# Expert weights in two column chunks, a ring of 18 pieces, and four wide experts in place of five

**Trace summary.** The page is one execution under the profiler, slowest core; times in us unless marked ns, Lnnn a source line. Parts: engine busy times, 40 slices in busy tenths (PEclk is TensorE's granted clock), DMA queues, the critical chain, the costliest instruction groups (busy, mean ns, idle before and its releaser), DMA issues.

```text
span 1331.4 us, 21131 instructions
## 1 busy us (share of the span) xinstructions
PE 1253.5 (94%) x8477; PEld 675.0 (51%) x8477; DVE 327.4 (25%) x577; ACT 274.4 (21%) x496; POOL 40.2 (3%) x74
## 2 busy tenths in 40 slices
PE   5999999998997999998899999999989999999994
PEld 4887888886975344342344444434323444443321
DVE  3686555538664000110010011001001001100102
ACT  3475444436541000100000010000000001000101
POOL 2200000003100000000000000000000000000000
PEclk9999999999997999999899999999979999999997
DMA  8527555543384999999999999999999999999993
GB/s 296 178 64 253 202 184 186 184 169 101 136 312 167 350 348 380 394 394 394 394 394 394 393 393 387 352 392 394 394 393 394 393 393 394 382 352 388 393 394 153
DMA packets 189954, 419.74 MB, mean 315 GB/s; under 512 B 12256, under 2 KB 35056, under 8 KB 189856
## 3 DMA queue, kind: packets, MB, share of 16 engines
q1 hardware_dynamic: 187744, 412.07, 83.2%
q0 software_dynamic: 2112, 6.33, 1.5%
HBM read 417.30 MB, written 1.05 MB: 314 GB/s over the span
## 4 chain that ended last, share of the span: by engine, by line
PE 82%; DMA 6%; SPq 6%; ACT 3%; DVE 2%; issue 1%; DVEq 0%; ACTq 0%
PE bank L1864 25%; PE bank L1895 12%; PE bank L1844 9%; PE bank L1478 8%; PE bank L1482 7%; PE bank L1481 7%; PE bank L1879 5%; SPq L567 4%; DMA ring<-in_w_down_e 3%; PE bank L1801 2%; PE bank L1825 2%; DMA ring<-in_w_up_e 2%; SPq L576 1%; DMA raw<-in_w_in 1%; PE bank L1907 1%
## 5 line engine op out<-in xcount | busy, mean ns | idle before, releaser
L1864 PE MATMUL bank<-ring,xT 128*64 128x512 f32 x1792 | 401.4, 600 | 3.3 <-DMA ring<-in_w_up_e 3.2
L1864 PEld LDWEIGHTS bank<-ring,xT 128*64 128x64 f32 x1792 | 124.2, 138 | 255.0 <-issue 246.8
L1895 PE MATMUL bank<-ring,aT_turned 128*64 128x512 f32 x896 | 203.1, 593 | 6.2 <-DMA ring<-in_w_down_e 6.2
L1389 DVE TENSOR_TENSOR acts_main<-sg_main,bank 128x256 f32<-128x256 f32 x56 | 23.6, 422 | 501.6 <-ACT sg_main L956 501.6
L1844 PE MATMUL bank<-ring,xT 128*32 128x256 f32 x2240 | 133.9, 390 | 8.0 <-DMA ring<-in_w_up_e 8.0
L1895 PEld LDWEIGHTS bank<-ring,aT_turned 128*64 128x64 f32 x896 | 63.8, 137 | 136.2 <-issue 128.1
L956 ACT ACTIVATE sg_main<-bank 128x256 f32<-128x256 f32 x56 | 21.5, 384 | 466.4 <-PE bank L1864 466.4
L1844 PEld LDWEIGHTS bank<-ring,xT 128*32 128x32 f32 x2240 | 69.5, 111 | 65.0 <-issue 13.0
L1879 PE MATMUL bank<-ring,aT_turned 128*32 128x256 f32 x1120 | 69.1, 387 | 7.6 <-DMA ring<-in_w_down_e 5.9
L1478 PE MATMUL bank<-hi,eT_hi 128*128 128x512 f32 x176 | 70.4, 400 | 1.7 <-DVE eT_lo L1245 1.7
L1482 PE MATMUL bank<-hi,eT_lo 128*128 128x512 f32 x176 | 68.8, 391 | 0.0
(11 more groups left out here) (231 smaller groups left out, 1310.4 us busy)
## 6 DMA issues: line engine op xcount, KB each, us to landing
ring<-in_w_gate_e SPq DMA_DIRECT2D x224, 512.0 KB, 10.4
ring<-in_w_up_e SPq DMA_DIRECT2D x224, 512.0 KB, 11.5
ring<-in_w_down_e SPq DMA_DIRECT2D x224, 512.0 KB, 10.6
raw<-in_w_gate_d SPq DMA_DIRECT2D x11, 1024.0 KB, 5.2
raw<-in_w_up_d SPq DMA_DIRECT2D x11, 1024.0 KB, 7.8
raw<-in_w_down_d SPq DMA_DIRECT2D x11, 1024.0 KB, 8.0
raw<-in_w_out SPq DMA_DIRECT2D x8, 1024.0 KB, 4.8
raw<-in_w_in SPq DMA_DIRECT2D x8, 960.0 KB, 10.3
```

What stands on the lines that cost most here:

```text
L1864: last = mm(A_MAIN[j * MAIN:(j + 1) * MAIN, :].rearrange("p (a n) -> p a n", a=2), xt[:, k, 0:MAIN], pair[:, :, j * GROW:(j + 1) * GROW], ...
L1895: last = mm(D_MAIN[j * MAIN:(j + 1) * MAIN, :], aT_turned[:, (k % 2) * P + (k // 2) * MAIN:(k % 2) * P + (k // 2 + 1) * MAIN], ring[s][:, ...
```

**Old kernel.**

| what | before |
|---|---|
| median of 3 runs | 1329.07 us (1328.12 to 1330.23) |
| the profiled execution: its time, its span | 1333.19 us, 1331.4 us |
| TensorE matmul busy | 1253.5 us, 94% |
| VectorE, ScalarE busy | 327.4 us, 274.4 us |
| mean granted clock of TensorE | 0.976 |
| moved by DMA | 419.74 MB, mean 315 GB/s |
| of that through the ring | 672 issues of 512 KB, 352.3 MB |

**Reference program.**

```python
def swiglu(h, w_gate, w_up, w_down):
    return (jax.nn.silu(h @ w_gate) * (h @ w_up)) @ w_down

def moe_swiglu(h, w_router, w_gate, w_up, w_down):
    logits = jnp.einsum('bsd,de->bse', h, w_router).astype(jnp.float32)
    top_val, top_idx = lax.top_k(logits, TOP_K)
    gates = jax.nn.softmax(top_val, axis=-1)
    combine = jnp.sum(jax.nn.one_hot(top_idx, N_EXPERTS, dtype=jnp.float32) * gates[..., None],
                      axis=-2).astype(h.dtype)
    out = jnp.zeros_like(h)
    for e in range(N_EXPERTS):
        out = out + combine[..., e:e + 1] * swiglu(h, w_gate[e], w_up[e], w_down[e])
    return out
```

**Patch.** The hidden width is cut into two chunks, of 2048 and 1536 columns. In each all gate rows are loaded and multiplied first, then all up rows; a gate or up piece is 128 rows of one matrix (rows of 8 KB or 6 KB in place of 2 KB), a down piece two blocks of 128 rows as before, now in one issue. The ring has 18 pieces. Four experts are wide in place of five, and wide and narrow visits alternate. The buffers for silu(gate) and the turned products grow and move, and gather, scatter and gates share the PSUM banks of gate.

```diff
@@ -27,13 +27,16 @@
 FC = 256
 KF = FC // P
 DCH = D_FF // FC
-EC = 512
-ECN = D_FFE // EC
+CHUNKS = (2048, 1536)
+ECN = len(CHUNKS)
+assert sum(CHUNKS) == D_FFE
 MAIN, EXTRA = 64, 32
 CAP = MAIN + EXTRA
-WIDE = 5
-TURN_ORDER = (0, 7, 1, 2, 6, 3, 4, 5)
-GROW, GWIDE = EC // 2, EC // 4
+WIDE = 4
+TURN_ORDER = (0, 7, 1, 6, 2, 5, 3, 4)
+DOWN = tuple(f // (2 * P) for f in CHUNKS)
+VISIT = ECN * 2 * KD + sum(DOWN)
+MROW, XROW = CHUNKS[0] // 2, CHUNKS[0] // 4
 HG = 3
 KPOS = 3 * P
 NEG = -3.0e38
...
@@ -144,10 +147,14 @@
 TURNED_HI, TURNED_LO = HI + 5 * SLOT, LO + 5 * SLOT
 
 
-RING_E = (0, 1, 6, 7, 12, 13, 15, 16, 14, 2, 8, 3, 9, 4)
+RING_E = (0, 1, 6, 7, 12, 13, 15, 16, 14, 2, 8, 3, 9, 4, 10, 5, 11, 17)
 NRING = len(RING_E)
-assert 6 * ECN % NRING == 0
...
-                elif q >= 8:
+                elif 8 <= q < 14:
                     sp.wait_ge(piece_used, base + (9, 9, 10, 10, 11, 11)[q - 8])
...
+                elif q == 14:
+                    wait_full(sp, 1, "o11")
+
+            def load_rows(x, e, kind, c):
+                src = {"gate": w_gate_e, "up": w_up_e}[kind]
+                a, n = sum(CHUNKS[0:c]), CHUNKS[c]
+                for k in range(KD):
+                    q = piece_no(x, kind, c, k)
+                    ring_free(x, q)
+                    s = slot_of(x, q)
+                    sp.dma_start(ring[s][:, 0:n], src[0, ts(e, 1), k * P:(k + 1) * P, a:a + n].rearrange("a p n -> p (a n)"))\
+                        .then_inc(weights_loaded[s], 16)
+
+            def load_down(x, e, c):
+                for i in range(DOWN[c]):
+                    q = piece_no(x, "down", c, i)
+                    ring_free(x, q)
+                    s = slot_of(x, q)
+                    first = sum(CHUNKS[0:c]) + 2 * i * P
+                    sp.dma_start(ring[s][:, :].rearrange("p (k n) -> p k n", k=2),
+                                 w_down_e[0, ts(e, 1), first:first + 2 * P, :].rearrange("a (k p) n -> p (a k) n", p=P))\
...
+                load_rows(visit, e_now, "gate", 0)
+                if visit:
+                    load_down(visit - 1, e_last, 1)
+                load_rows(visit, e_now, "up", 0)
+                load_rows(visit, e_now, "gate", 1)
+                load_down(visit, e_now, 0)
+                load_rows(visit, e_now, "up", 1)
+            load_down(EXPERTS - 1, e_now, 1)
...
+            def silu(x, c):
+                w = CHUNKS[c] // 4
+                if wide(x):
+                    m = wide_before(x) * ECN + c
+                    act.wait_ge(extra_full, m * 8 + 4)
+                    activation(acts_extra[:, 0:w], G_EXTRA[:, 0:w], ACT.Silu).then_inc(extra_silu, 1)
+                wait_used(act, x, piece_no(x, "gate", c, KD - 1))
+                activation(acts_main[:, 0:w], G_MAIN[0][:, 0:w], ACT.Silu)
+                activation(acts_main[:, w:2 * w], G_MAIN[1][:, 0:w], ACT.Silu).then_inc(main_silu, 1)
...
+            def gate_up_product(x, c):
+                w = CHUNKS[c] // 4
+                if wide(x):
+                    m = wide_before(x) * ECN + c
+                    dve.wait_ge(extra_silu, m + 1)
+                    dve.wait_ge(extra_full, m * 8 + 8)
+                    V_.tensor_tensor(acts_extra[:, 0:w], acts_extra[:, 0:w], U_EXTRA[:, 0:w], ALU.mult).then_inc(extra_gated, 1)
+                dve.wait_ge(main_silu, chunks_before(x) + c + 1)
+                wait_used(dve, x, piece_no(x, "up", c, KD - 1))
+                V_.tensor_tensor(acts_main[:, 0:w], acts_main[:, 0:w], U_MAIN[0][:, 0:w], ALU.mult)
+                V_.tensor_tensor(acts_main[:, w:2 * w], acts_main[:, w:2 * w], U_MAIN[1][:, 0:w], ALU.mult).then_inc(main_gated, 1)
...
+            def weights_of(x, q):
+                pe.wait_ge(weights_loaded[slot_of(x, q)], loaded_at(x, q))
+                return ring[slot_of(x, q)]
...
+            def project(x, kind, c, ks):
...
+                main, extra = (G_MAIN, G_EXTRA) if kind == "gate" else (U_MAIN, U_EXTRA)
+                w = CHUNKS[c] // 4
+                if wide(x):
+                    for k in ks:
+                        piece = weights_of(x, piece_no(x, kind, c, k))
+                        for j in range(4):
+                            last = mm(extra[j * EXTRA:(j + 1) * EXTRA, 0:w], xt[:, k, MAIN:CAP], piece[:, j * w:(j + 1) * w],
+                                      start=(k == 0), stop=(k == KD - 1))
+                            if k == KD - 1:
+                                last.then_inc(extra_full, 1)
+                for k in ks:
+                    piece = weights_of(x, piece_no(x, kind, c, k))
+                    for s in range(2):
+                        for j in range(2):
+                            last = mm(main[s][j * MAIN:(j + 1) * MAIN, 0:w], xt[:, k, 0:MAIN],
+                                      piece[:, (2 * j + s) * w:(2 * j + s + 1) * w], start=(k == 0), stop=(k == KD - 1))
+                            if s:
+                                last.then_inc(weights_used[j], 1)
+
...
+            def sum_down(x, c):
...
+                blocks = 2 * DOWN[c]
+                for first in range(0, blocks, blocks // 2):
+                    ks = range(first, first + blocks // 2)
+                    if wide(x):
+                        each = blocks // 4
+                        for k in ks:
+                            piece = weights_of(x, piece_no(x, "down", c, k // 2))
+                            a = (k % each) * P + (k // each) * EXTRA
+                            for j in range(4):
+                                last = mm(D_EXTRA[j * EXTRA:(j + 1) * EXTRA, 0:256], aT_extra[:, a:a + EXTRA],
+                                          piece[:, (k % 2) * D + j * 256:(k % 2) * D + (j + 1) * 256],
+                                          start=(c == 0 and k == 0), stop=(c == ECN - 1 and k == blocks - 1))
+                                if c == ECN - 1 and k == blocks - 1:
+                                    last.then_inc(extra_summed, 1)
+                    each = blocks // 2
+                    for k in ks:
+                        piece = weights_of(x, piece_no(x, "down", c, k // 2))
+                        a = (k % each) * P + (k // each) * MAIN
+                        for j in range(2):
+                            last = mm(D_MAIN[j * MAIN:(j + 1) * MAIN, :], aT_main[:, a:a + MAIN],
+                                      piece[:, (k % 2) * D + j * BK:(k % 2) * D + (j + 1) * BK],
+                                      start=(c == 0 and k == 0), stop=(c == ECN - 1 and k == blocks - 1))
+                            if k % 2:
+                                last.then_inc(weights_used[j], 1)
...
-                    before = (x, c - 1) if c else (x - 1, ECN - 1) if not alone and x else None
-                    if wide(x):
-                        gate_up_extra(x, c)
-                    if before is not None and wide(before[0]):
-                        down_extra(*before)
-                    gate_up_main(x, c)
+                    n = chunks_before(x) + c
+                    before = (x, 0) if c else (x - 1, 1) if not alone and x else None
...
+                    project(x, "gate", c, FIRST_K)
                     if before is not None:
-                        down_main(*before)
-                    turn_acts(x, c)
-                    if c in (1, 2) and not alone and x:
-                        scatter(x - 1, c - 1)
-                    if c == 3 and not alone and x < EXPERTS - 1:
-                        if x:
-                            pe.wait_ge(added, x * 4)
+                        turn_acts(*before)
+                    project(x, "gate", c, SECOND_K)
+                    if before is not None:
+                        sum_down(*before)
+                    elif not (isinstance(x, int) and x == 0):
+                        pe.wait_ge(aT_turned_ready, n)
+                    project(x, "up", c, FIRST_K)
+                    pe.wait_ge(main_silu, n + 1)
+                    if c == 0 and not alone and x < EXPERTS - 1:
                         gather(x + 1)
-                    if c == 4:
+                    if c and not alone and x:
+                        scatter(x - 1, 1)
+                    project(x, "up", c, SECOND_K[0:2])
+                    if c == 0 and not alone and x:
+                        if x < EXPERTS - 1:
+                            pe.wait_ge(xT_front, x + 2)
+                            pe.wait_ge(xT_back, x + 2)
+                        scatter(x - 1, 0)
+                    if c:
                         turn_gates(x)
+                    project(x, "up", c, SECOND_K[2:])
                 if alone or x == EXPERTS - 1:
-                    if wide(x):
-                        down_extra(x, ECN - 1)
-                    down_main(x, ECN - 1)
+                    turn_acts(x, 1)
+                    sum_down(x, 1)
                     for t in range(TT):
                         scatter(x, t)
                     pe.wait_ge(added, x * 4 + 4)
```

(195 more changed lines are left out.)

86 lines of the change are left out of this document (17 added, 69 removed).

**Forecast.** Weight transfers mostly bound the experts' stage: ring full at 426 us, 805 us at 414 GB/s, 15 us first visit, 5 us chunk seams, last landing at 1251, then 21 us to the end: 1272 us, range 1255 to 1303.

**Outcome.** The edit saved 4.1% of the run time.

The changed kernel takes 1275.22 us (median of 4 runs, 1273.07 to 1276.86) against 1329.38 us before (1328.12 to 1330.23). The ratio is 0.9592, with a 95% interval of 0.9575 to 0.9609: 54 us or 4.1% faster. The profiled execution had a time of 1273.07 us and a span of 1271.3 us.

What follows compares the result with a forecast made beforehand.

Steps and rivals of the forecast that it cites:

- The stage is bound by its transfers: Experts' stage: mostly bound by weight transfers, 352.3 MB at 394 GB/s, while TensorE has gaps of 8 us in 50.
- A rate of 414 GB/s: Weight transfers in the experts' stage: estimated rate for the mixture of longer rows, 333.4 MB in 805 us.
- Four more pieces are worth about 10 us: Ring before the experts' stage: four more pieces land in the idle 15 us, worth about 10 us.
- The ring full with 18.9 MB at 426 us: Start of the experts' stage: the sum's starting point, a full ring at 426 us with 333.4 MB still to move.
- 15 us lost in the first visit: First, wide visit: the ring is full, TensorE's 121 us against 106 us costs 15 us.
- 5 us at the seams of the chunks: Chunk seams in the experts' stage: waits there add 5 us to the sum.
- 23 us are lost before where two wide visits follow each other: Kernel before, after 430 us: landings due at 1287 us come at 1310, as successive wide visits leave the ring full.
- If longer rows bring nothing: Experts' stage: case without gain from 8 and 6 KB rows; the same sum gives about 1300 us.
- A wide visit's 38 us of TensorE: Experts' stage: the change takes one wide visit's extra 38 us from TensorE (wide about 121 us, narrow 83).
- Two further passes if the fifth expert has over 64 tokens: Strongest way to slower: two more passes over all eight experts, 16 x 121 us, some 3200 us in all; slower 0.08.

**Why the prediction was right, and where it missed.**

The main cause of the 54 us is the rate of the weight transfers, 416 GB/s in place of 394, through rows of 8 and 6 KB in place of 2 KB. With the gate and up rows cut back to 2 KB, and each piece loaded in two issues, the kernel took 1319.3 us, 44 us more than the changed kernel's 1275.2. With rows of 4 and 3 KB and as many issues it took 1292.5, so the number of issues is not what costs these 27 us. The medians of a packet in the traces are 86 ns for 2048 bytes, 161 for 4096, 236 for 6144 and 312 for 8192. From 2048 to 8192 bytes this is 6144 bytes in 226 ns, or 27.2 bytes per ns and engine, 435 GB/s with 16 engines, and about 11 ns that each packet costs whatever its length. The Trainium skill, "DMA: Bandwidth & Descriptors", section "Where 436 GB/s comes from", states a ceiling of 435.2 GB/s for the 16 ports; the slope of these packets agrees with it. The Trainium skill, "DMA: Bandwidth & Descriptors", section "Why small descriptors are slow (HBM only)", tells of a fixed overhead per packet, and the trace agrees in kind, with the 11 ns.

The forecast was 1272 us (range 1255 to 1303), with the last weights landing at 1251 us; in the trace they landed at 1250.6. The sum is right to 1 us because its larger terms hold and its small misses cancel: its rate was 2 GB/s too low (4 us too long), and it put 0.5 MB too much into the full ring. The other 3 us to the median are no step of the kernel: the trace has a span of 1271.3 us and was the fastest of the four executions. Point by point:

- **The stage is bound by its transfers.** Right. Between the two traces the last landing moved by 59.8 us, the span by 60.1, and the rest behind it stayed at 21 us. About 4 of the 60 arose ahead of the experts' stage in the one traced execution of the kernel before, where the stage starts at 423.0 us; with four wide experts, and the part ahead of it unchanged, it starts at 419.0 as after the change. The medians are 54 us apart.
- **A rate of 414 GB/s, estimated from a swing between 387 and about 410 read as 2 KB against 4 KB rows.** Right: 416, and the packets confirm the reading: 2048 bytes in 86 ns and 4096 in 161 are 381 and 407 GB/s with 16 engines. The forecast shows no working for 414. Taken on in the same way, a fixed cost per packet and a slope, its two rates would have given about 417 for rows of 8, 6 and 4 KB.
- **Four more pieces are worth about 10 us.** Right: with a ring of 14 in place of 18 the changed kernel took 1286.1 us, 11 more. What lands early is 3.7 MB, 9 us.
- **The ring full with 18.9 MB at 426 us, then 15 us lost in the first visit, since TensorE is slower there than its transfers.** Right. The 18 pieces are 18.4 MB, as two of them are of 768 KB; they were in at about 414 us, and no more came until 426. From then to 550 us 367 GB/s x 124 us make 45.5 MB, which need 109 us at 416 GB/s: 15 us lost.
- **5 us at the seams of the chunks.** The size held, the place did not: from 550 to 1200 us nothing is lost, and the last 25.6 us run at 339 GB/s, which is 5 us of 416. The DMA share falls to 0.84 there: engines run out of work at different times. A packet of 4096 bytes in 160 ns is 26 GB/s for one engine, and the rate falls first to about 230 GB/s, which is nine engines. The runs with 4 KB rows and with 14 pieces end in the same way, and the one with 2 KB rows ends with 39, 28 and 24 GB/s in its last 6 us, about one engine, and loses 6 us by it. The kernel before and the run with five wide experts end within 4 us. What makes the engines finish apart is open.
- **23 us are lost before where two wide visits follow each other, which alternation would let the ring absorb.** The step that missed: the place was wrong, and with it the size. With four wide experts and the alternation, and nothing else of the change, the kernel before gained 6 us (1323.7). Dips to 367 and 356 GB/s behind the first visit went, some 9 us, but as much lies in the first visit (297 and 325 GB/s between 430 and 500 us), which is wide in both orders. The changed kernel too loses some 21 us: from 430 us to its last landing it takes 821 us for 332.7 MB, which are 800 at 416 GB/s. The forecast of 1272 did not suffer by it, since its sum counted the loss of the first visit anew.
- **If longer rows bring nothing, the same sum gives about 1300 us.** Wrong, the measured time of that case is 1319. The first miss is in the sum: its own terms, with 333.4 MB at 394 GB/s (846 us) and 121 - 112 = 9 us in the first visit, give 426 + 846 + 9 + 5 + 21 = 1307. The other 12 us are small: in the trace with 2 KB rows the transfers ran at 392 to 393 GB/s (5 us), the waits in the first visit and the slow end took 18 us in place of 14 (308, 336 and 351 GB/s up to 500 us, 10 us lost, and 6 at the end), and the median is 3 us above the traced span. Against the changed kernel the slower rate is paid almost in full: the last weights land 45 us later, where 334.0 MB at 393 in place of 416 GB/s alone give 47. The ring is full at 426 us at either rate, with 334.0 MB missing, and from 430 us on the first visit's loss shrinks by only 3 us (10.3 against 13.5).
- **A wide visit's 38 us of TensorE have no term of their own in the sum, only the waits on a full ring.** Right for the kernel before, where four wide experts and the alternation bring 6 us. At 416 GB/s they matter more: with five wide experts and the old order the changed kernel took 1299.1 us, 24 more, and TensorE had no gaps from 430 to 1250 us.
- **Two further passes if the fifth expert has over 64 tokens.** They did not run: the trace has 368 issues into the ring, those of eight visits.

The parts don't add up, and should not: undone one at a time they cost 44 (rows), 24 (fifth expert and order) and 11 us (ring), 79 in all for a gain of 54. From the other side, all but the long rows brought 10 us, and four wide experts with the alternation 6. Transfers and TensorE are so close that either, made longer, takes the kernel's end with it.

**What to carry to other kernels.**

Where a stage streams weights with the DMA engines full, look at the rate in slices of a few microseconds: if it swings with the kind of piece, the length of a contiguous row is worth time, and going from 2 KB to 8 and 6 KB raised it from 394 to 416 GB/s here. Take the second limit down with the first: the higher rate was worth its full amount only because one wide pass left TensorE too (and the order changed with it; with both put back 24 of the 54 us were gone). Buffers filled ahead of a stage count once, by the bytes that can land before it; between the visits a larger ring brought nothing that these runs show.

**What the runs showed of the hardware that was not expected.**

- Splitting a transfer into two halves of 64 partitions, with its rows left whole at 8 KB, took a packet of 8192 bytes from 312 to 574 ns (medians) and the kernel from 1275 us to between 1710 and 1772 us. The Trainium skill, "DMA: Bandwidth & Descriptors", section "The descriptor swizzle", states that in a transfer to 128 partitions engines 0 to 7 write the even ports, which serve partitions 0 to 63, and engines 8 to 15 the odd ones. If a transfer to one half has all its engines on half of the ports, a packet should take about twice the time. The measured factor of 1.84 fits this inference, but no run here tells the ports from another cause.
